# Forget logits computed beside the first head's projection, with its stationary blocks, turned by TensorE and scanned

### Which function is being tuned?

```python
# layer 1 (kind == 1); hdn = rms_norm(x, norm_g[1])
proj = hdn @ b_w_in[j]                       # 1024 x (4 * 1024 + 8)
q, k, v, z = jnp.split(proj[..., :4 * WIDTH], 4, axis=-1)
f_logit = (proj[..., 4 * WIDTH:] + b_f_bias[j]).astype(jnp.float32)
log_f = jax.nn.log_sigmoid(f_logit).transpose(0, 2, 1)      # 8 heads x 512
q = rms_norm(split_heads(q, N_HEADS), b_q_norm[j])
k = rms_norm(split_heads(k, N_HEADS), b_k_norm[j])
c = jnp.cumsum(log_f, axis=-1)
scores = q @ k.T * scale + (c[..., :, None] - c[..., None, :])   # causal, then softmax
y = merge_heads(softmax(scores) @ v) * jax.nn.silu(z)
x = x + y @ w_out[i]
```

### What does the change do?

In layer 1 the forget logits are made during the projection of the first head, in all four tiles of tokens. For each of the 8 blocks of a tile, behind the product of `hT_hi` with the high part of the head's weights, comes one of `hT_hi` with the 16 columns of the forget weights (high and low part), and behind the product of `hT_hi` with the low part comes one of `hT_lo` with the 8 columns of the high part. The logits then lie with the tokens on the partitions (128 x 8 for each tile). VectorE adds the bias, which is now loaded to all partitions, and the parts; log-sigmoid is made on 128 x 32 instead of 8 x 512; four transposes behind the gate projection turn it to 8 x 512, and VectorE scans it from PSUM. ScalarE copies the high part of the scan behind the exponential of the gate instead of ahead of it. The stationary block of 40 columns, its clearing by GpSimd and the 8-partition buffers go away.

```diff
...
@@ -89,8 +89,7 @@
         mask = sb("mask", [P, P])
         junk = sb("junk", [P, 2, P], BF16)
         onehot = sb("onehot", [P, HEADS])
-        wf = sb("wf", [P, KC, LO_ROW + HEADS], F32R)
-        fbias = sb("fbias", [HEADS, 1])
+        wf = sb("wf", [P, KC, 2 * HEADS], F32R)
         ssx = sb("ssx", [P, TILES, 2])
         msx = sb("msx", [P, TILES])
         ssq = sb("ssq", [P, 2, 2])
...
@@ -195,6 +194,10 @@
                 return first_raw[:, k, :] if j == 0 else (w_raw[:, k, :] if k < RAW else first_raw[:, k - RAW, :])
             return w_raw[:, k % RAW, :]
+        def with_forget(layer, h):
+
+            return layer == 1 and isinstance(h, int) and h == 0
+
         def turn_bank(layer, t):
             return 3 if layer == 0 and t == 1 else QT_BANK
...
@@ -211,9 +214,11 @@
                       (QT_BANK, t, slice(cols.start + CH // 2, cols.stop))]
         spare = sin_t[:, :, :, :].rearrange("p a b n -> p (a b n)")
-        f_lo, f_all = spare[0:HEADS, 0:SEQ], spare[0:HEADS, SEQ:2 * SEQ]
-        f_exp = rot[:, :, :, :].rearrange("p a b n -> p (a b n)")[0:HEADS, :]
+        f_all = spare[0:HEADS, SEQ:2 * SEQ]
+        f_log = spare[:, 0:P].rearrange("p (f t h) -> p f t h", f=4, t=TILES)
         ones = cos_t[:, :, :, :].rearrange("p a b n -> p (a b n)")[0:HEADS, SEQ:2 * SEQ]
+
+        fbias = cos_t[:, 1, 0, 0:HEADS]
         def normed(layer, t):
...
@@ -310,6 +314,7 @@
                                  norm_g[layer + 1].partition_broadcast(P)).then_inc(gain_in[layer + 1], 16)
                     sp.dma_start(cos_t[:, 0, 0, :], b_q_norm[0].partition_broadcast(P)).then_inc(qk_gain_in, 16)
                     sp.dma_start(cos_t[:, 0, 1, :], b_k_norm[0].partition_broadcast(P)).then_inc(qk_gain_in, 16)
+                    sp.dma_start(fbias, b_f_bias[0].partition_broadcast(P)).then_inc(qk_gain_in, 16)
             for n, (_, t, cols) in enumerate(out_parts):
                 sp.wait_ge(x_added, TILES * OUT_CHUNKS * (LAYERS - 1) + n + 1)
                 sp.dma_start(out[0, t * P:(t + 1) * P, cols], xs[:, t, cols]).then_inc(out_saved, 16)
...
@@ -363,9 +368,18 @@
                 for k in ks:
                     if isinstance(h, int) and h == 0 and k % 4 == 0:
                         pe.wait_ge(hTlo_set, 2 * (TILES * layer + t) + k // 4 + 1)
-                    mm = three(banks[:, qkv_bank(layer, h, t), 0:3 * P],
-                               [((hT_hi[:, k, t * P:(t + 1) * P], hT_lo[:, k, t * P:(t + 1) * P]),
-                                 (w_hi[:, slot, k, 0:3 * P], w_lo[:, slot, k, 0:3 * P]))], k == 0, k == KC - 1)
+                    xh, xl = hT_hi[:, k, t * P:(t + 1) * P], hT_lo[:, k, t * P:(t + 1) * P]
+                    wh, wl = w_hi[:, slot, k, 0:3 * P], w_lo[:, slot, k, 0:3 * P]
+                    bank = banks[:, qkv_bank(layer, h, t), :]
+                    if not with_forget(layer, h):
+                        mm = three(bank[:, 0:3 * P], [((xh, xl), (wh, wl))], k == 0, k == KC - 1)
+                        continue
+                    first, last = k == 0, k == KC - 1
+                    pe.matmul(bank[:, 0:3 * P], xh, wh, start=first, stop=False)
+                    pe.matmul(banks[:, FORGET_BANK, 2 * HEADS * t:2 * HEADS * (t + 1)], xh, wf[:, k, :], start=first, stop=False)
+                    pe.matmul(bank[:, 0:3 * P], xh, wl, start=False, stop=False)
+                    pe.matmul(banks[:, FORGET_BANK, 2 * HEADS * t:2 * HEADS * t + HEADS], xl, wf[:, k, 0:HEADS], start=False, stop=last)
+                    mm = pe.matmul(bank[:, 0:3 * P], xl, wh, start=False, stop=last)
                 if k == KC - 1:
                     mm.then_inc(a_done, 1)
...
@@ -373,6 +387,9 @@
                 a = TILES * (HEADS * layer + h) + t
                 wait(pe, qkn_set, a - 1)
+                if with_forget(layer, h):
+                    pe.wait_ge(wf_split, 2)
+                    pe.wait_ge(pTlo_set, 3 * HEADS)
                 if isinstance(a, int) and a == TILES:
                     for k in range(KC):
                         first_w(1, k)
...
@@ -473,15 +490,11 @@
                              (w_hi[:, 1, k, w], w_lo[:, 1, k, w])) for k in range(HEADS)], True, True)
                 mm.then_inc(o_done, 1)
-            def forget():
-
-                pe.wait_ge(wf_split, 2)
-                pe.wait_ge(hTlo_set, 2 * TILES * LAYERS)
-                pe.wait_ge(pTlo_set, 3 * HEADS)
-                for k in range(KC):
-                    pe.matmul(banks[0:LO_ROW + HEADS, FORGET_BANK, :], wf[:, k, :], hT_hi[:, k, :], start=k == 0, stop=False)
-                    mm = pe.matmul(banks[0:LO_ROW + HEADS, FORGET_BANK, :], wf[:, k, :], hT_lo[:, k, :],
-                                   start=False, stop=k == KC - 1)
+            def turn_forget():
+
+                pe.wait_ge(f_step, 5)
+                for t in range(TILES):
+                    mm = pe.transpose(banks[0:HEADS, FORGET_BANK, t * P:(t + 1) * P], f_log[:, 3, t, :], ident[:, :])
                 mm.then_inc(f_done, 1)
             def first(layer):
...
@@ -511,11 +524,11 @@
                 else:
                     qkv(layer, 0, 0, 0)
                     turn_hidden(layer, TILES - 1)
-                    qkv(layer, 0, 0, 1)
-                    forget()
-                    qkv(layer, 0, 0, 2)
-                    qkv(layer, 0, 0, 3)
+                    for t in range(1, TILES):
+                        qkv(layer, 0, 0, t)
                 zproj(layer, 0, 0)
+                if layer == 1:
+                    turn_forget()
                 turn_qk(layer, 0)
             def period(layer, h, s):
...
@@ -685,7 +698,7 @@
                     read_qkv(layer, 0, 0, 2)
                     split_w(layer, 1, 1, (5,))
                     read_qkv(layer, 0, 0, 3)
-                    act.wait_ge(small_in, 32)
+                    act.wait_ge(small_in, 16)
                     act.activation(wf[:, :, 0:HEADS], wf_raw[:, :, :], ACT.Copy).then_inc(wf_split, 1)
                 else:
                     read_qkv(layer, 0, 0, 0)
...
@@ -693,21 +706,20 @@
                     split_w(layer, 1, 1, (0, 1))
                     read_qkv(layer, 0, 0, 1)
                     split_w(layer, 1, 1, (2, 3))
-                    act.wait_ge(f_done, 1)
-                    act.activation(f_lo, banks[LO_ROW:LO_ROW + HEADS, FORGET_BANK, :], ACT.Copy).then_inc(f_act, 1)
                     read_qkv(layer, 0, 0, 2)
                     split_w(layer, 1, 1, (4, 5))
-                    act.wait_ge(f_step, 2)
-                    act.activation(f_exp, f_exp, ACT.Exp, scale=-1.0).then_inc(f_act, 1)
-                    act.wait_ge(f_act, 2)
-                    act.activation(f_exp, f_exp, ACT.Ln, bias=1.0).then_inc(f_act, 1)
                     read_qkv(layer, 0, 0, 3)
+                if layer == 1:
+                    act.wait_ge(f_step, 3)
+                    act.activation(f_log[:, 1], f_log[:, 1], ACT.Exp, scale=-1.0).then_inc(f_act, 1)
+                    act.wait_ge(f_step, 4)
+                    act.activation(f_log[:, 2], f_log[:, 1], ACT.Ln).then_inc(f_act, 1)
                 split_w(layer, 1, 1, (6, 7))
+                exp_z(layer, 0)
                 if layer == 1:
-                    act.wait_ge(f_step, 4)
+                    act.wait_ge(f_step, 6)
                     act.wait_ge(consts_set, 1)
                     act.activation(crows[0:HEADS, :], f_all, ACT.Copy).then_inc(chi_set, 1)
-                exp_z(layer, 0)
                 split_qk(layer, 0)
             def period(layer, h, s):
...
@@ -927,23 +939,37 @@
                 dve.tensor_tensor(xs[:, t, cols], banks[:, bank, 0:cols.stop - cols.start], xs[:, t, cols],
                                   ALU.add).then_inc(x_added, 1)
-            def forget_logits():
-
+            def read_forget():
+
+                logits = f_log[:, 0]
+                part = banks[:, FORGET_BANK, 0:2 * HEADS * TILES].rearrange("p (t n) -> p t n", t=TILES)
+                dve.wait_ge(a_done, TILES * HEADS + TILES)
+                dve.tensor_tensor(logits, part[:, :, 0:HEADS], bcast(fbias, TILES), ALU.add).then_inc(f_step, 1)
+                dve.wait_ge(f_step, 1)
+                dve.tensor_tensor(logits, part[:, :, HEADS:], logits, ALU.add).then_inc(f_step, 1)
+
+            def log_sigmoid():
+
+                f, e, ln, lf = (f_log[:, n] for n in range(4))
+                dve.wait_ge(f_step, 2)
+                dve.scalar_tensor_tensor(out=e, in0=f, scalar=-1.0, in1=f, op0=ALU.mult,
+                                         op1=ALU.max).then_inc(f_step, 1)
                 dve.wait_ge(f_act, 1)
-                dve.scalar_tensor_tensor(out=f_all, in0=banks[0:HEADS, FORGET_BANK, :], scalar=fbias[:, 0:1], in1=f_lo,
-                                         op0=ALU.add, op1=ALU.add).then_inc(f_step, 1)
-                dve.wait_ge(f_step, 1)
-                dve.scalar_tensor_tensor(out=f_exp, in0=f_all, scalar=-1.0, in1=f_all, op0=ALU.mult,
```

(37 more changed lines are left out.)

### What did one profiled run look like?

How to read it: one execution, slowest core, us unless ns; L and a number is a source line. 1 busy time by engine, 2 the same in 40 slices (tenths; PEclk the granted TensorE clock), 3 DMA queues, 4 the chain that set the end, 5 groups by cost and what they waited for, 6 DMA issues and landing times.

```text
span 565.7 us, 9786 instructions
## 1 busy us (share of the span) xinstructions
PE 558.7 (99%) x3118; PEld 516.2 (91%) x3118; DVE 342.6 (61%) x824; ACT 249.7 (44%) x762; POOL 268.2 (47%) x320
## 2 busy tenths in 40 slices
PE   6999999999999999999999999999999999999998
PEld 4999999999999999888888999999999999998887
DVE  3788585859594949473553755656565646464621
ACT  5737272626263636152544635444444444442400
POOL 5857272727171818162656454545353536360700
PEclk9999999999999999999999999999999999999999
DMA  9823132313131313123423261415140615030221
GB/s 263 231 61 110 57 93 57 94 56 93 56 93 56 96 52 104 45 76 110 123 68 83 83 102 34 104 35 130 28 121 24 112 30 130 24 124 2 74 94 56
DMA packets 77068, 47.82 MB, mean 85 GB/s; under 512 B 3953, under 2 KB 71281, under 8 KB 77042
## 3 DMA queue, kind: packets, MB, share of 16 engines
q1 hardware_dynamic: 77040, 47.49, 31.5%
q10 hardware_dynamic: 2, 0.00, 0.0%
HBM read 45.39 MB, written 2.10 MB: 84 GB/s over the span
## 4 chain that ended last, share of the span: by engine, by line
PE 98%; DMA 1%; SPq 0%; DVE 0%; ACT 0%; issue 0%
PE banks L325 26%; PE banks L326 26%; PE banks L327 26%; PE banks L456 5%; PE banks L441 3%; PE banks L408 2%; PE banks L426 2%; PE banks L430 2%; PE banks L425 2%; PE banks L357 1%; DMA first_raw<-in_a_w_in_dram 1%; PE banks L429 1%; PE banks L482 0%; PE banks L483 0%; SPq L292 0%; DVE hT_lo L782 0%
## 5 line engine op out<-in xcount | busy, mean ns | idle before, releaser
L1061 POOL TENSOR_TENSOR w_lo<-w_raw,w_hi 128x512 fp32r<-128x512 f32 x147 | 188.3, 1311 | 63.0 <-ACT w_hi L586 63.0
L325 PE MATMUL banks<-w_hi,hT_hi 128*128 128x384 f32 x512 | 175.6, 343 | 1.0 <-DVE hT_lo L782 1.0
L327 PE MATMUL banks<-w_hi,hT_lo 128*128 128x384 f32 x512 | 171.6, 335 | 0.0
L326 PE MATMUL banks<-w_lo,hT_hi 128*128 128x384 f32 x512 | 171.6, 335 | 0.0
L1077 POOL TENSOR_TENSOR msq<-ssq,eps 128x2 f32<-128x2 f32 x64 | 14.3, 224 | 186.4 <-ACT junk L622 186.3
L325 PEld LDWEIGHTS banks<-w_hi,hT_hi 128*128 128x128 f32 x512 | 96.5, 188 | 1.9 <-POOL w_lo L1061 1.6
L326 PEld LDWEIGHTS banks<-w_lo,hT_hi 128*128 128x128 f32 x512 | 96.5, 189 | 0.1
L327 PEld LDWEIGHTS banks<-w_hi,hT_lo 128*128 128x128 f32 x512 | 96.3, 188 | 0.0
L586 ACT ACTIVATE w_hi<-w_raw 128x512 fp32r<-128x512 f32 x148 | 85.0, 646 | 20.2 <-DMA w_raw<-in_b_w_in_dram 14.4
L622 ACT ACTIVATE junk<-banks 128x128 bf16<-128x128 f32 x128 | 34.3, 274 | 115.8 <-PE banks L327 115.8
L906 DVE RECIPROCAL gz<-gz 128x128 f32<-128x128 f32 x64 | 58.1, 931 | 0.5
(11 more groups left out here) (113 smaller groups left out, 883.9 us busy)
## 6 DMA issues: line engine op xcount, KB each, us to landing
w_raw<-in_b_w_in_dram SPq DMA_DIRECT2D x64, 256.0 KB, 3.7
w_raw<-in_a_w_in_dram SPq DMA_DIRECT2D x52, 256.0 KB, 3.0
w_raw<-in_w_out_dram SPq DMA_DIRECT2D x32, 256.0 KB, 2.9
first_raw<-in_a_w_in_dram SPq DMA_DIRECT2D x12, 256.0 KB, 5.6
out_dram<-xs SPq DMA_DIRECT2D x7, 256.0 KB, 2.1
xs<-in_x_dram SPq DMA_DIRECT2D x3, 512.0 KB, 5.8
xs<-in_x_dram SPq DMA_DIRECT2D x2, 256.0 KB, 3.2
gz<-in_norm_g_dram SPq DMA_DIRECT2D x1, 512.0 KB, 3.7
```

What stands on the lines that cost most here:

```text
L325: pe.matmul(dst, ah, bh, start=first and m == 0, stop=False)
L326: pe.matmul(dst, ah, bl, start=False, stop=False)
L327: mm = pe.matmul(dst, al, bh, start=False, stop=last and m == n - 1)
L1061: pool.tensor_tensor(w_lo[:, slot, k, :], raw, f32(w_hi[:, slot, k, :]), ALU.subtract).then_inc(wlo_set, by)
```

### How fast was the old version?

| | before |
|---|---|
| time, median of 3 runs (lowest to highest) | 568.78 us (567.68 to 569.24) |
| the profiled execution: its own time, its span | 567.49 us, 565.7 us |
| PE busy, products | 558.7 us (99%), x3118 |
| PEld busy, weight loads | 516.2 us (91%), x3118 |
| DVE busy | 342.6 us (61%) |
| ACT busy | 249.7 us (44%) |
| POOL busy | 268.2 us (47%) |
| granted TensorE clock, mean | 1.0 |
| chain that ended last | PE 98%, DMA 1% |

### Faster or slower?

Slower: a run takes 0.81% more time than it did.

The changed kernel takes 573.14 us (median of 4 runs, 572.36 to 573.61) against 568.72 us (567.68 to 569.24): 4.4 us more, a ratio of 1.0081, 95% interval 1.0063 to 1.0098. The profiled execution took 572.75 us, its span is 571.0 us.

A forecast was written before the change was run, and what follows sets the result against it. The prediction took TensorE, busy in 99% of the span, to bound the kernel. 7.0 + 0.45 - 3.72 = +3.8 us, with a 0.2 us wait +4.0, gave 572.8 us, range 570.5 to 575.0.

The forecast's parts named there:

- main term: Layer 1's first projection: 64 small products at about 0.11 us each, read as weight load, cost 7.0 us.
- a wide product behind a small one waits for its own load: In layer 1's first projection, the next wide product's load can only start when the small one does; about 0.11 us each.
- TensorE's sum: Layer 1: 7.0 for small products plus 0.45 for transposes less 3.72 for the removed forget block, +3.8 us.
- 0.45 for the four transposes: Behind the gate projection: four added transposes cost about 0.45 us, half of the eight that take 0.80.
- a wait of the scores for the scan: Behind layer 1's gate projection: TensorE may wait some 0.2 us at the scores, as the scan now starts later.
- about 5: From the forget transposes' end: scan, copy of its high part, low part and q and k split halves take about 5 us.
- the scan before as over while the gate projection still ran: Kernel before, layer 1: the scan of 2.19 us ended while the gate projection still ran.

### Why was the prediction right in its main term and missed a smaller one?

The forecast was 572.8 us, 4.0 more than before; the kernel takes 573.14, 4.4 more.

**Main cause.** Every one of the 64 small products (a stationary block of 128 columns, past which 16 or 8 columns stream) costs TensorE 0.11 us, a 128-column weight load that nothing hides, and TensorE is busy in 99% of the span. Leaving the 64 products out brought the changed kernel from 573.14 to 565.8 us, from 1.0081 to 0.9961 of the kernel before. The work that they replace, 16 products of 512 columns, had taken 3.72 us. With four transposes added, and with what came back elsewhere, TensorE's path to the first scores of layer 1 grew by 3.63 us of the 4.4; the rest comes from a load that moved.

**What the 0.11 us are.** The prediction read them from products of 128 columns that start 0.11 us apart, as the load of the stationary block, and said that a wide product behind a small one waits for its own load. That held. The stationary block of a small product is that of the wide one beside it, but it is loaded again for each product. With the small products' blocks cut to 32 columns, and their place kept, the time stayed at 572.66 us: the load that is exposed is the wide product's. With the small products in a row behind the wide ones of a tile the time stayed at 573.03 us, 0.11 us from start to start, now each with its own load exposed. With both, they started 0.03 us apart and the kernel took 567.8 us. Neither the change of banks nor a fixed price of an instruction explains these four times. The Trainium skill, "TensorE: Matmul & The Clock Gate", section "LDWEIGHTS (loading the stationary operand)", gives a load's time in ns as the stationary block's columns divided by 1.2. An estimate from it is 107 ns for 128 columns and 27 ns for 32. The runs agree: 0.11 us and 0.03 us between starts.

**TensorE's sum.** Forecast: 7.0 for the small products, 0.45 for the four transposes, less 3.72, makes 3.8 us. Measured from the first projection of layer 1 to its first scores: 3.63 us. The transposes took 317.74 - 317.31 = 0.43 us. The small products took 7.24 us. In the last three tiles it was 5.45: 18.05 us, from 293.81 to 311.86, for what had taken 4.26 + 8.34. In the first tile it was 1.79: 6.06 us for 4.40, and of these 4.40 TensorE had spent 0.13 waiting for the last hidden tile. That wait is gone, and the turn of that tile takes 0.79 us instead of 0.98: while the first projection runs longer, the tile gets ready. So 0.32 us came back, which the forecast did not have.

**A wait that did not come.** The prediction gave 0.2 us to a wait of the scores for the scan, which now starts behind the gate projection. There was none: from the transposes of q and k to the scores TensorE took 5.07 us, against 5.04. What the scores need was ready 321.85 - 317.74 = 4.11 us after the forget transposes, where the prediction had put about 5. That difference is the scan: it took 1.21 us, where the sum had the 2.19 us of the scan before. The prediction also read the scan before as over while the gate projection still ran. It ended at 310.71 + 2.19 = 312.90 us, 0.40 behind the start of the transposes of q and k at 312.50, and the scores did not wait for it either.

**The term that was missing.** The prediction did not look at where the bias's load goes. The change moves it from the start of the kernel to the moment between the layers, ahead of the first weights of layer 1 in the same queue. Its issue takes 0.43 us, and ScalarE gets those weights 0.9 us later (7.48 us after the gain's issue, instead of 6.60). Behind them in order come the squares of the hidden state on ScalarE, the weights' low part and the norm's factor on GpSimd, and the norm on VectorE, which starts 12.74 us after the gain's issue instead of 11.85. TensorE needs all of it some 14.4 us after that issue (an estimate: 14.02 for the first four transposes and half of the 0.79 us that all eight take), and with 1.41 us for the norm it would have been ready at 14.15. But the norm took 2.44 us. GpSimd had begun its next subtraction at 271.55, ahead of VectorE's second operation at 271.8, and that one took 1.77 us instead of 0.75; in the kernel before VectorE's began at 270.14, 0.06 us ahead of GpSimd's, and it was the subtraction that took longer (1.85 us, 1.30 elsewhere). So TensorE waited 0.62 us and started layer 1 0.87 us later. That the load brings the delay is shown: put alone into the kernel before, it made the same distance of 28.56 us (27.69 without), and 569.17 us instead of 568.53, a ratio of 1.0014 (1.0005 to 1.0022). Moved back to the start in the changed kernel it brought the distance to 27.93 us and the time to 571.51 us. That the order of GpSimd and VectorE makes the most of it is read from the eight traces, which all agree; no run changed that order alone.

Together 3.63 + 0.87 = 4.5 us, for 4.4 between the medians. The prediction's 4.0 came this near in part by luck: the missing 0.87 us and the two small overestimates (0.17 in TensorE's sum, 0.2 in the wait) partly cancel. The profiled executions differ by 5.3 us; 0.77 of that arises at the kernel's start, which varies by more than that among kernels that are the same there.

### What carries over to other kernels?

Count a small product by its weight load, not by its columns: "the same stationary block" saves nothing where each product loads it anew, and 8 or 16 columns are too few to hide the next load of 128. Where few outputs are wanted, let the narrow operand be stationary and stream the long one: 16 products of 0.233 us did here what 64 of 0.11 us do. And when a diff moves a load, however small, look at what is queued behind it: a bias of 8 numbers ahead of the first weights of a layer cost 0.87 us of TensorE, through three engines that work in order, two of which then met in another order than before.

### What did the runs show of the hardware?

- A weight load of 128 columns hides whole under a product of 384 columns (0.173 us from start to start), and only the next one does: a load begins when the product before its own starts (302.12 and 302.12, 302.30 and 302.30 us).
- The trace's own duration of a load is not its price: 0.19 us for 128 columns and 0.11 for 32, where starts were 0.11 and 0.03 us apart.
- In the trace a product that waits for its load is not shown as idle time. It starts in place and is longer: 0.42 us instead of 0.34 behind a small product.
- Where a subtraction of GpSimd on the weights and an operation of VectorE overlapped, the one that had started second took longer. The second half of the norm took 1.77 us behind GpSimd's start and 0.75 ahead of it, and the subtraction itself 1.85 us when it was second instead of 1.30.
- The scan over 8 x 512 took 2.19 us with both operands in SBUF, in two traces, and 1.21 us with one of them in PSUM, in six others. In the first two GpSimd was subtracting the parts of the weights when the scan began, and its two operations took 2.98 and 2.99 us instead of 2.54; in the other six it had ended. The 0.98 us are near the 1.02 that the norm lost in the same way, with its operands where they were; but no run moved the operand or the neighbour alone, so the two aren't told apart.
